# Token rows read back behind the last expert's weights, and decay pre-activations in four row groups of the TensorE array

**Profile.** One profiled execution on the slowest core, in us unless ns is written; L12 is line 12 of the kernel. 1 busy time (PEld: TensorE's weight loads), 2 busy tenths in 40 slices (PEclk: granted clock), 3 DMA queues, 4 the chain that ended last, 5 costly groups with the idle time before them and its releaser, 6 DMA issues.

```text
span 1339.1 us, 24267 instructions
## 1 busy us (share of the span) xinstructions
PE 1323.7 (99%) x10761; PEld 470.6 (35%) x10761; DVE 462.6 (35%) x850; ACT 170.5 (13%) x277; POOL 109.4 (8%) x119
## 2 busy tenths in 40 slices
PE   9999999999999999999999999999999999999996
PEld 3544555554333333333333333333333333333331
DVE  3189886977130403122121304031221212130405
ACT  3443624123100000000000000000000000000002
POOL 0300000110100101010000001010100000000000
PEclk9999999999999999999999999999999999999999
DMA  9733731247799999999999999999999999999995
GB/s 316 252 126 134 251 111 36 83 157 288 278 424 421 424 419 415 431 417 428 418 427 419 426 419 426 420 421 426 414 431 415 429 418 426 420 427 418 430 406 221
DMA packets 64349, 470.88 MB, mean 352 GB/s; under 512 B 5685, under 2 KB 17794, under 8 KB 39738
## 3 DMA queue, kind: packets, MB, share of 16 engines
q1 hardware_dynamic: 57184, 451.56, 81.4%
q0 software_dynamic: 6320, 18.45, 4.6%
q10 hardware_dynamic: 810, 0.37, 0.1%
HBM read 456.99 MB, written 13.37 MB: 351 GB/s over the span
## 4 chain that ended last, share of the span: by engine, by line
PE 95%; DMA 2%; DVE 1%; issue 1%; ACT 0%; POOL 0%; POOLq 0%; DVEq 0%
PE psum L1273 49%; PE psum L1289 15%; PE psum L1300 8%; PE psum L843 8%; PE psum L1117 4%; PE psum L885 2%; PE psum L1059 2%; DMA ring<-in_exp_w_dram 2%; PE psum L850 1%; PE psum L930 1%; PE psum L1069 1%; PE psum L863 1%; PE psum L786 0%; PE psum L1023 0%; PE psum L1028 0%
## 5 line engine op out<-in xcount | busy, mean ns | idle before, releaser
L1273 PE MATMUL psum<-ring,both 128*32 128x512 f32 x6144 | 664.8, 593 | 0.6 <-issue 0.6
L1273 PEld LDWEIGHTS psum<-ring,both 128*32 128x32 f32 x6144 | 199.4, 110 | 457.5 <-issue 457.3
L2205 DVE TENSOR_TENSOR both<-both,psum 128x512 f32<-128x512 f32 x48 | 50.4, 1051 | 555.7 <-PE psum L1273 555.7
L1289 PE MATMUL psum<-ring,both 128*32 128x512 f32 x2048 | 231.1, 592 | 0.0
L1626 ACT ACTIVATE both<-psum 128x512 f32<-128x512 f32 x48 | 28.7, 597 | 934.0 <-PE psum L1273 934.0
L1300 PE MATMUL psum<-ring,both 128*32 128x512 f32 x1024 | 118.6, 592 | 2.9 <-DMA ring<-in_exp_w_dram 2.9
L1289 PEld LDWEIGHTS psum<-ring,both 128*32 128x32 f32 x2048 | 66.6, 110 | 153.2 <-issue 153.2
L843 PE MATMUL psum<-ring,feat 128*128 128x512 f32 x240 | 104.3, 593 | 0.0
L701 POOL DMA_INDIRECT both<-xn_dram,both x45 | 49.5, 1101 | 579.2 <-DVE both L2216 569.8
L2235 DVE SCALAR_TENSOR_TENSOR both<-psum,both 64x512 f32<-64x512 f32 x32 | 24.0, 749 | 177.7 <-PE psum L1300 177.5
L1117 PE MATMUL psum<-ring,both 128*128 128x512 f32 x160 | 71.2, 596 | 0.0
(11 more groups left out here) (312 smaller groups left out, 632.3 us busy)
## 6 DMA issues: line engine op xcount, KB each, us to landing
ring<-in_exp_w_dram SPq DMA_DIRECT2D x192, 2048.0 KB, 17.6
ring<-in_ada_w_dram SPq DMA_DIRECT2D x8, 2048.0 KB, 7.9
ring<-in_w_in_dram SPq DMA_DIRECT2D x4, 2048.0 KB, 14.5
ring<-in_ada_w_dram SPq DMA_DIRECT2D x6, 1024.0 KB, 11.3
ring<-in_w_out_dram SPq DMA_DIRECT2D x2, 2048.0 KB, 12.2
acc_dram<-x POOLq DMA_DIRECT2D x5, 512.0 KB, 3.1
xn_dram<-feat POOLq DMA_DIRECT2D x5, 512.0 KB, 5.2
x<-acc_dram SPq DMA_DIRECT2D x5, 512.0 KB, 18.0
```

The source lines that it names most:

```text
L1273: mm = nc.tensor.matmul(role_bank(role)[f4 * PART:(f4 + 1) * PART, :], xe[:, kt, part * PART:(part + 1) * PART], w[:, kt % 2, f4 * 512:(f4 ...
L1289: mm = nc.tensor.matmul(role_bank("Y_A")[at:at + PART, :], h[:, c, part * PART:(part + 1) * PART], w[:, f, half * 512:(half + 1) * 512], s ...
L2205: role_stored(nc.vector.tensor_tensor(h_rows[:, part, :].rearrange("p (c a) -> p a c", a=PART), silu_h[:, part % 2, :].rearrange("p (a c) ...
```

**Timings so far.**

| what | value |
|---|---|
| device time, three runs | 1337.55, 1339.00, 1339.12 us (median 1339.0) |
| the profiled execution's own time | 1340.9 us |
| its span | 1339.1 us |
| TensorE busy in the span | 1323.7 us (99%) |
| VectorE, ScalarE, GpSimd busy | 462.6, 170.5, 109.4 us |
| DRAM traffic | 470.88 MB, 352 GB/s in the mean |

**Reference program.**

```
h = rmsnorm(x) * (1 + scale1) + shift1
p = h @ w_in                                   # q, k, v, g, a_f, a_b, u, sv
la_f = log_sigmoid(p[a_f] @ wa2_f + ba_f) / 16  # rank 16, 4 heads of 64
la_b = log_sigmoid(p[a_b] @ wa2_b + ba_b) / 16
o = bidirectional gated linear attention(q, k, v, la_f, la_b)
s = gated MLP over chunks of 128 tokens
x = x + gate1 * concat(o, s) @ w_out
h2 = rmsnorm(x) * (1 + scale2) + shift2
x = x + gate2 * expert_choice_moe(h2)           # 16 experts, width 2048
y = rmsnorm(x) * final_norm_w                   # prompt and sample rows
```

**Change tried.** It has two parts.

In the trunk, the sample low-rank sums are no longer split into partial sums over channels. Each group of 32 columns now takes one tile of 128 tokens and sums over all eight channel tiles, so the result has the complete sums of token tile `t` on partitions `32t` to `32t + 31`, 128 columns wide. The second product runs with a contraction over 32 partitions: four row groups of the array, one token tile each, four banks, heads in the outer loop. All four banks are waited for ahead of the first. The prompt part keeps the old form; TensorE waits for the copy of the prompt sums only behind the sample products. VectorE copies 128 x 128 instead of 128 x 512, and adds the bias in five operations of 128 x 512, one per token tile, the bias broadcast along the tokens.

At the end, SyncE reads the token rows back behind the last weight piece instead of between pieces 8 and 9. ScalarE squares the prompt rows of the last expert and takes their root first and the five tiles of token rows afterwards; VectorE runs `scale_tiles` between `finish_prompt_rows` and `finish_sample_rows` instead of ahead of both.

```diff
-        aT = both[:, 8192:8832]
+        aT = both[:, 8192:8192 + 2 * P]
...
@@ sync @@
             for m in range(EXPERT_LOADS):
-                if m == 9:
-                    sp.wait_ge(acc_saved, 16 * (TILES + LAST))
-                    for t in OUT_ORDER:
-                        sp.dma_start(x[:, t, :], acc_dram[t * P:(t + 1) * P, :]).then_inc(acc_loaded[t], 16)
                 wait_expert_chunk_read(sp, m - RING, LAST)
                 load_expert_chunk(m, LAST)
-
+            sp.wait_ge(acc_saved, 16 * (TILES + LAST))
+            for t in OUT_ORDER:
+                sp.dma_start(x[:, t, :], acc_dram[t * P:(t + 1) * P, :]).then_inc(acc_loaded[t], 16)
@@ tensor @@
-            for name, lo, hi in (("aS", 0, SAMPLE), ("aP", SAMPLE, TOK)):
-                n = JOB[name,]
-                wait_bank_free(pe, n)
-                for i in range(2):
-                    for gr in range(4):
-                        kt = 4 * i + gr
-                        mm = nc.tensor.matmul(bank(n)[gr * PART:(gr + 1) * PART, 0:hi - lo], w_a[:, kt, :], hT[:, kt, lo:hi],
-                                              start=(i == 0), stop=(i == 1))
-                filled(mm, n)
+            n = JOB["aS",]
+            wait_bank_free(pe, n)
+            for kt in range(KT):
+                for t in range(ST):
+                    mm = nc.tensor.matmul(bank(n)[t * PART:(t + 1) * PART, 0:P], w_a[:, kt, :], hT[:, kt, t * P:(t + 1) * P],
+                                          start=(kt == 0), stop=(kt == KT - 1))
+            filled(mm, n)
+            n = JOB["aP",]
+            wait_bank_free(pe, n)
+            for i in range(2):
+                for gr in range(4):
+                    kt = 4 * i + gr
+                    mm = nc.tensor.matmul(bank(n)[gr * PART:(gr + 1) * PART, 0:P], w_a[:, kt, :], hT[:, kt, SAMPLE:TOK],
+                                          start=(i == 0), stop=(i == 1))
+            filled(mm, n)
             wait_stored(pe, JOB["aS",])
+            for t in range(ST):
+                wait_bank_free(pe, JOB["zS", t])
+            for hd in range(HEADS):
+                for t in range(ST):
+                    n, rows = JOB["zS", t], slice(t * PART, (t + 1) * PART)
+                    mm = nc.tensor.matmul(bank(n)[:, hd * P:(hd + 1) * P], a_up[rows, hd, :], aT[rows, 0:P], start=True, stop=True)
+                    if hd == HEADS - 1:
+                        filled(mm, n)
             wait_stored(pe, JOB["aP",])
-            for hd in range(HEADS):
-                n = JOB["zS", hd]
-                wait_bank_free(pe, n)
-                filled(nc.tensor.matmul(bank(n), a_up[:, hd, :], aT[:, 0:SAMPLE], start=True, stop=True), n)
             n = JOB["zP",]
             wait_bank_free(pe, n)
             for hd in range(HEADS):
-                mm = nc.tensor.matmul(bank(n)[:, hd * P:(hd + 1) * P], a_up[:, hd, :], aT[:, SAMPLE:TOK], start=True, stop=True)
+                mm = nc.tensor.matmul(bank(n)[:, hd * P:(hd + 1) * P], a_up[:, hd, :], aT[:, P:2 * P], start=True, stop=True)
@@ scalar @@
+            act.wait_ge(last_p_added, 1)
+            nc.scalar.activation(last_sq_p, last_rows_p, ACT.Square, accum_out=stats[0:CAP_P, 145:146]).then_inc(last_p_squared, 1)
+            act.wait_ge(last_p_recip, 1)
+            nc.scalar.activation(stats[0:CAP_P, 148:149], stats[0:CAP_P, 147:148], ACT.Sqrt).then_inc(last_p_rs, 1)
             for i, t in enumerate(OUT_ORDER):
                 act.wait_ge(acc_loaded[t], 16)
                 nc.scalar.activation(y_out[:, t, :], x[:, t, :], ACT.Square, accum_out=stats[:, 130 + i:131 + i]).then_inc(y_squared, 1)
...
-            act.wait_ge(last_p_added, 1)
-            nc.scalar.activation(last_sq_p, last_rows_p, ACT.Square, accum_out=stats[0:CAP_P, 145:146]).then_inc(last_p_squared, 1)
-            act.wait_ge(last_p_recip, 1)
-            nc.scalar.activation(stats[0:CAP_P, 148:149], stats[0:CAP_P, 147:148], ACT.Sqrt).then_inc(last_p_rs, 1)
@@ vector @@
-            for hd in range(HEADS):
-                n = JOB["zS", hd]
+            for t in range(TILES):
+                n = JOB["zS", t] if t < ST else JOB["zP",]
                 wait_filled(dve, n)
-                stored(nc.vector.tensor_scalar(z3[:, hd, 0:SAMPLE], bank(n), vecs[:, V_BA + hd:V_BA + hd + 1], None, ALU.add), n)
-            n = JOB["zP",]
-            wait_filled(dve, n)
-            for hd in range(HEADS):
-                ins = nc.vector.tensor_scalar(z3[:, hd, SAMPLE:TOK], bank(n)[:, hd * P:(hd + 1) * P],
-                                              vecs[:, V_BA + hd:V_BA + hd + 1], None, ALU.add)
-            stored(ins, n)
+                stored(nc.vector.tensor_tensor(z3[:, :, t * P:(t + 1) * P], bank(n).rearrange("p (h n) -> p h n", h=HEADS),
+                                               vecs[:, V_BA:V_BA + HEADS, None].to_broadcast([P, HEADS, P]), ALU.add), n)
...
-                if last:
-                    scale_tiles()
-                else:
+                if not last:
...
                 if last:
                     link_final(ins)
                     finish_prompt_rows()
+                    scale_tiles()
                     finish_sample_rows()
```

More of the change, by code:

```diff
@@ L1781, in _ @@
                 ins.then_inc(hp_dve, 1)
-            for name, lo, hi in (("aS", 0, SAMPLE), ("aP", SAMPLE, TOK)):
+            for i, name in enumerate(("aS", "aP")):
                 n = JOB[name,]
                 wait_filled(dve, n)
-                stored(nc.vector.tensor_copy(aT[:, lo:hi], bank(n)[:, 0:hi - lo]), n)
+                stored(nc.vector.tensor_copy(aT[:, i * P:(i + 1) * P], bank(n)[:, 0:P]), n)
             z3 = z.rearrange("p (h n) -> p h n", h=HEADS)
             cum3 = cum.rearrange("p (h n) -> p h n", h=HEADS)
-            for hd in range(HEADS):
-                n = JOB["zS", hd]
+            for t in range(TILES):
+                n = JOB["zS", t] if t < ST else JOB["zP",]
                 wait_filled(dve, n)
-                stored(nc.vector.tensor_scalar(z3[:, hd, 0:SAMPLE], bank(n), vecs[:, V_BA + hd:V_BA + hd + 1], None, ALU.add), n)
-            n = JOB["zP",]
-            wait_filled(dve, n)
-            for hd in range(HEADS):
-                ins = nc.vector.tensor_scalar(z3[:, hd, SAMPLE:TOK], bank(n)[:, hd * P:(hd + 1) * P],
-                                              vecs[:, V_BA + hd:V_BA + hd + 1], None, ALU.add)
-            stored(ins, n)
+                stored(nc.vector.tensor_tensor(z3[:, :, t * P:(t + 1) * P], bank(n).rearrange("p (h n) -> p h n", h=HEADS),
+                                               vecs[:, V_BA:V_BA + HEADS, None].to_broadcast([P, HEADS, P]), ALU.add), n)
             nc.vector.memset(ones, 1.0).then_inc(ones_ready, 1)
@@ L2161, in scale_tiles @@
                 mean_recip(stats[:, 135:135 + TILES], stats[:, 130:130 + TILES], D, y_recip, link_final)
-                dve.wait_ge(final_loaded, 16)
                 dve.wait_ge(y_rs, 1)
@@ L2173, in finish_prompt_rows @@
                 mean_recip(stats[0:CAP_P, 147:148], stats[0:CAP_P, 145:146], D, last_p_recip, link_final)
+                dve.wait_ge(final_loaded, 16)
                 dve.wait_ge(last_p_rs, 1)
```

**Predicted.** TensorE, 99% busy, was taken as the bound, leaving the decay stage's waits and the end. The end's 6.95 us loss minus the trunk's 2.2 gain is 4.75; on the 1339.0 median, 1343.8 us; range 1341.6 to 1347.4.

**Effect.** New time over old: 1.0030, so close to no change.

The change made the kernel slower: 1343.06 us (median of 12 runs, 1341.31 to 1345.55) against 1339.25 us (12 runs, 1337.55 to 1341.57) for the kernel before on the same chip. The ratio is 1.0030, with a 95% interval of 1.0022 to 1.0038, so it costs 3.8 us (2.9 to 5.1). The forecast was 1343.8.

A forecast was written before the change was run, and what follows sets the result against it.

The forecast's parts named there:

- the 6.95 forecast: At the end, the sample scatter starts 6.95 us later than before, with the 3.28 us from the vanished stall already included.
- `aS`: Decay stage, the new sample sums: 64 instructions of 128 columns at 0.0275 us each, 1.76 us in all.
- `zS`: Decay stage, second sample product: 0.93 us with four row groups side by side, 1.87 two at a time, 4.2 without overlap.
- What is late next: Decay stage: `zP` waits for ScalarE's `qkP` copies, TensorE idles about a microsecond, and the gain is 2.2 us.
- I carry 2.2 us to the end: From the trunk to the end: VectorE and all load issues shift alike, so the whole 2.2 us gain lasts.
- The stall: Last expert: without the token reads ahead, TensorE no longer waits for the last weight piece and ends 3.28 us earlier.
- Up to the fifth scaling: At the end, from `Y_B` at 1317.82 through prompt rows, table load, squares and root, the five scalings end at 1336.8.
- The fifth write and GpSimd: At the end: fifth tile's write takes 4.2 us, then GpSimd's prompt scatter 0.79 + 0.86; sample scatter starts 6.95 us later.
- the sample rows decide: Rival, at the end: VectorE's sample rows count, not the fifth write; 5.4 - 2.2 = 3.2 us slower, 1342.2; 20%.
- The sample rows: At the end, VectorE's sample rows begin only after the scalings and take 4.15 us, ending 5.4 us later than before.
- The table load: ScalarE, before the prompt root: 1.28 us load now on the path; rival with a real drain adds 1.4, 1345.2, 6%.

The follow-up runs named there:

- experiment 5: Changed kernel with the sample product's loops swapped (token tile outside, heads inside), so consecutive products use the same row group and bank; 1342.56 us, one run.
- Experiment 8: Kernel of experiment 7 with `zP` and three value products moved to other PSUM banks; 1334.25 us, ratio 0.9971 to the kernel before.
- Experiment 1: Changed kernel with the reads and the ScalarE and VectorE order at the end put back; 1337.55 us, ratio 0.9984 to the kernel before.
- experiment 6: Changed kernel with a small early Sqrt on ScalarE, loading the table before `Y_B` comes; 1342.87 us, ratio 1.0027 to the kernel before.
- experiment 10: Same kernel as experiment 8, timed again on another chip; 1333.67 us, ratio 0.9960 to the kernel before.
- experiment 7: Changed kernel, end reordered: ScalarE squares token rows first, VectorE scales their tiles before sample rows, prompt rows last; 1336.15 us, ratio 0.9980 to before.

**Why the prediction was right, and where it was off.**

Direction and size were right: +4.75 forecast, +3.8 measured, inside the range. The mechanism was right up to the fifth scaling; behind it the path of a rival, not the one in the sum, came last. The closeness is in part luck, since two errors point opposite ways: the end costs 1.4 us less than the 6.95 forecast, and the trunk gives 0.5 less than 2.2. Measured, 1343.06 lies between the forecast of 1343.8 and that rival's 1342.2. By its own steps:

- **`aS`.** Forecast 1.76 us for 64 instructions, measured 69.53 - 67.76 = 1.77. A fixed charge for each matmul, which the Trainium skill (TensorEngine Tiling (Array Packing), Instruction Overhead) gives as about 60 cycles, would be 25 ns at 2.4 GHz on top of each, if it is added to the columns; the page's own example, one column as slow as 60, can also be read as a floor, which 128 columns clear. This trace shows no such addition: the instructions follow each other at 27.7 ns, and the same 8192 columns took, tail included, 1.90 us in 16 instructions before and 1.96 us in 64 now, where 48 more charges of 25 ns would be 1.2 us.
- **`zS`.** Forecast 0.93 us, measured 1.10 from its start to `zP`'s in the kernel where nothing waits (71.75 to 72.85). Of the three prices, 0.93, 1.87 and 4.2, the first was the nearest, and experiment 5 shows the other order at 2.82.
- **What is late next.** `zP` behind the `qkP` copies: forecast with an idle time of about a microsecond and a gain of 2.2, measured 0.79 and 2.16. Experiment 8 takes the limit away, and 0.86 more with it.
- **"I carry 2.2 us to the end."** This step was incomplete. I followed VectorE up to 147.12 and took all loads to shift alike. The `u` piece is issued earlier alike, but the forecast never asked when it lands. Before, it was there within 8.2 us; now it took 8.7, and 0.5 of the 2.16 us went there. Experiment 1 shows a whole gain of 2.1 us (0.7 to 3.6).
- **The stall.** Forecast to go, 3.28 us: no wait for weights, `Y_B` after 6.91 us.
- **Up to the fifth scaling.** Forecast 1336.8 with `Y_B` at 1317.82, 19.0 us behind it. Measured 18.9.
- **The fifth write and GpSimd.** This is the mis-sized step. I took the write at 4.2 us, its median before, and GpSimd's start on the prompt rows at 0.79. The write took 3.04, near the other end that I had named, 3.1; the start took 0.27, released by the write now and by VectorE before. Together 1.68 us less. The prompt scatter did wait for the fifth write, as forecast, but VectorE's sample rows then came last, by about 0.2 us. That was the rival *the sample rows decide*, given 20%: it said 5.4, the profile says 5.56. The five writes of before landed after 3.8 to 5.9 us, issued from 1314.5 to 1320.1 us, most of them while the last expert weights were under way until 1319.1; in the changed kernel they had only each other (407 GB/s from 1328 to 1332) and landed after 2.7 to 3.0. By that the lower end was the nearer row.
- **The sample rows** took 1336.25 - 1331.90 = 4.35 us against 4.15: the small product, two instructions, took 0.56 us instead of 0.35, at half the granted clock (see the end).
- **The table load.** 1.28 us, root 0.02 us behind it. The Trainium skill (ScalarE: Activation LUTs, What ACT_TABLE_LOAD costs) adds a drain of 1.38 us. No gap of that kind stands behind the load, and experiment 6, which takes the load off the path, gave 0.95 and not over 2, so no drain shows on this path.

With the terms as measured, 5.56 - 2.16 + 0.5 = 3.9.

**What to carry to other kernels.**

A load that is moved to free an earlier one must be followed to its own consumers: here each half of the move, reads or order, was worse than the start, and the gain came only when each in-order engine did its work in the order in which the inputs arrive, with the long work that needs no late input put ahead of the short work that does. A stage that is made faster is worth the distance to the next late thing, so list every input of the following stages with its slack, weight pieces issued just in time among them. Where a transfer moves from a loaded time to an idle one, take its duration from an idle time.

**What the runs showed that I had not expected.**

- **Two paces of one stretch in the first expert.** The first 16 instructions of the up projection in the chain of waits, before and then after:

```profile
334.22 3.60 PE psum L1273 x16
```

```profile
331.04 1.92 PE psum L1281 x16
```

The mean granted clock was 0.57 from 334 to 338 us before, so most of that stretch ran at the 1.2 GHz level; after, from 331 to 335, it was 1.00. Just ahead of it TensorE had done the same in both: 8 instructions of 64 columns in 1.09 us, with 0.6 us idle on either side. The slower pace appears in six of the twelve profiles: all four with the old decay stage and two of the eight with the new one. Each profile is one execution. But the kernel with the other bank was profiled twice, and it shows both: 1.92 us in experiment 8 and 3.38 in experiment 10. So the pace differs between executions (or chips) of one kernel, and the slow stretch behind the stall in experiment 1 is another case. Whether the edit of the trunk also shifts the odds stays open; the balance of +3.9 against +3.8 measured comes out without it.

- **32 rows are cheap in turn too.** 0.088 us for each instruction of 32 x 128 that uses the same row group and bank as the one before (experiment 5), against 1.05 / 8 = 0.131 for the 128-row ones of `zP`, both with their tails, at the same 128 columns.
- **The small product.** Two instructions of one column took 0.35 us before and 0.56 in the changed kernel, after 11.1 us of idle time. The granted clock during the two goes with it: 1.00 before (0.35 us, after 2.44 us of idle time) and in experiment 1 (0.35, after 2.45), 0.68 in experiment 8 (0.42, after 2.90), 0.50 in experiment 7 (0.56, after 2.90) and in the changed kernel (0.56). 0.50 is the 1.2 GHz level. Two kernels with the same 2.90 us of idle time differ, so the length of the idle time alone does not set it.
